# One transformer-style layer in fp32: first four projection blocks worked row by row, output norm four rows at a time

**Trace summary.** One profiled execution on the slowest core, in us unless ns is written; L12 is line 12 of the kernel. 1 busy time (PEld: TensorE's weight loads), 2 busy tenths in 40 slices (PEclk: granted clock), 3 DMA queues, 4 the chain that ended last, 5 costly groups with the idle time before them and its releaser, 6 DMA issues.

```text
span 2184.3 us, 39777 instructions
## 1 busy us (share of the span) xinstructions
PE 2118.1 (97%) x15845; PEld 2067.0 (95%) x15845; DVE 731.5 (33%) x1142; ACT 752.0 (34%) x898; POOL 1432.8 (66%) x1100
## 2 busy tenths in 40 slices
PE   6999999989999999999999899999999999999995
PEld 5988999989999998999999899999999999999995
DVE  4557444476332322425633631111000111111224
ACT  4353333334422221333333543333333333333331
POOL 5765754556844442577877677777777777777773
PEclk9999999999999998999999999999999999999998
DMA  6654644444533332457754344444444444444442
GB/s 211 205 166 138 193 168 152 156 145 151 176 125 113 113 116 78 133 191 251 249 202 145 125 146 146 151 154 146 148 149 153 146 148 148 154 149 143 150 150 86
DMA packets 118886, 336.75 MB, mean 154 GB/s; under 512 B 14197, under 2 KB 46301, under 8 KB 118146
## 3 DMA queue, kind: packets, MB, share of 16 engines
q1 hardware_dynamic: 101842, 313.18, 44.2%
q10 hardware_dynamic: 16944, 22.15, 2.8%
HBM read 311.41 MB, written 23.88 MB: 153 GB/s over the span
## 4 chain that ended last, share of the span: by engine, by line
PE 76%; issue 11%; POOL 11%; DVE 2%; POOLq 0%; ACT 0%; DVEq 0%
PE bank L1383 22%; PE bank L1385 21%; PE bank L1384 21%; POOL w_lo L1363 11%; PE bank L563 3%; PE bank L1449 2%; PE bank L1451 2%; PE bank L1450 2%; PE bank L389 1%; PE bank L1474 0%; PE bank L1475 0%; PE bank L1478 0%; PE bank L657 0%; DVE arena L1170 0%; PE bank L667 0%
## 5 line engine op out<-in xcount | busy, mean ns | idle before, releaser
L1363 POOL TENSOR_TENSOR w_lo<-w_raw,w_hi 128x512 fp32r<-128x512 f32 (+1 forms) x1096 | 1432.6, 1332 | 718.0 <-ACT w_hi L1682 366.6
L1383 PE MATMUL bank<-x_hi,w_hi 128*128 128x320 f32 x3296 | 1037.1, 315 | 29.8 <-POOL w_lo L1363 29.6
L1384 PE MATMUL bank<-x_lo,w_hi 128*128 128x320 f32 x3296 | 1024.1, 311 | 0.0
L1385 PE MATMUL bank<-x_hi,w_lo 128*128 128x320 f32 x3296 | 1023.9, 311 | 0.0
L1383 PEld LDWEIGHTS bank<-x_hi,w_hi 128*128 128x128 f32 x3296 | 624.2, 189 | 40.3 <-issue 31.5
L1384 PEld LDWEIGHTS bank<-x_lo,w_hi 128*128 128x128 f32 x3296 | 624.4, 189 | 1.4
L1385 PEld LDWEIGHTS bank<-x_hi,w_lo 128*128 128x128 f32 x3296 | 624.2, 189 | 0.0
L1607 ACT ACTIVATE w_hi<-w_raw 128x1024 fp32r<-128x1024 f32 (+1 forms) x314 | 324.6, 1035 | 412.2 <-PE bank L1385 386.8
L1682 ACT ACTIVATE w_hi<-w_raw 128x1024 fp32r<-128x1024 f32 x180 | 188.6, 1057 | 464.6 <-PE bank L1385 413.7
L1383 PE MATMUL bank<-a_hi,w_hi 128*128 128x320 f32 x704 | 217.4, 309 | 0.0
L1384 PE MATMUL bank<-a_lo,w_hi 128*128 128x320 f32 x704 | 217.4, 309 | 0.0
(11 more groups left out here) (340 smaller groups left out, 1497.3 us busy)
## 6 DMA issues: line engine op xcount, KB each, us to landing
w_raw<-in_w_f SPq DMA_DIRECT2D x212, 512.0 KB, 3.9
w_raw<-in_w_fi SPq DMA_DIRECT2D x176, 512.0 KB, 3.6
w_raw<-in_w_fo SPq DMA_DIRECT2D x64, 512.0 KB, 3.5
front_scratch<-ev ACTq DMA_DIRECT2D x106, 160.0 KB, 2.2
w_raw<-in_w_br SPq DMA_DIRECT2D x32, 512.0 KB, 4.4
w_raw<-in_w_o SPq DMA_DIRECT2D x32, 512.0 KB, 3.6
arena<-front_scratch SPq DMA_DIRECT2D x24, 640.0 KB, 5.6
w_raw<-in_w_fo SPq DMA_DIRECT2D x32, 384.0 KB, 3.1
```

The source lines that it names most:

```text
L1363: low = nc.gpsimd.tensor_tensor(w_lo[:, q % RING, c0:c1], w_raw[:, q % RING, c0:c1], w_hi[:, q % RING, c0:c1].bitcast(F32), ALU.subtract)
L1383: pe.matmul(out, wh, hi[:, k0 + k, :], start=first and k == 0, stop=False)
L1384: pe.matmul(out, wh, lo[:, k0 + k, :], start=False, stop=False)
L1385: mm = pe.matmul(out, wl, hi[:, k0 + k, :], start=False, stop=last and k == tiles - 1)
```

**Timings so far.**

- time, median of three runs: 2185.98 us (2185.12 to 2186.93)
- the profiled execution's own time: 2186.07 us
- its span: 2184.3 us
- PE busy: 2118.1 us (97%)
- POOL, ACT, DVE busy: 1432.8, 752.0, 731.5 us
- bytes moved: 336.75 MB, 154 GB/s on average
- w_lo on POOL, 128 x 512: 1332 ns each, 1096 of them

**Task.**

```python
def layer(x):
    h = rmsnorm(x, norm_pre_mix)
    z = h @ w_in                          # 42 blocks of 128 columns, and 4 x 2048 columns of gates
    y = [rglru(z), gmlp(z), rwkv7(z), mlstm(z)]          # 512 wide each, with carried states
    merged = sum(sigmoid(z_gate[n]) * (y[n] @ w_branch[n]) for n in range(4))
    x = x + rmsnorm(merged @ w_out, norm_post_mix)
    hf = rmsnorm(x, norm_pre_ffn)
    g, u = split(hf @ w_ff_in, 2)
    ff = (silu(g) * u) @ w_ff_out
    return x + rmsnorm(ff, norm_post_ffn), states

def rmsnorm(x, g):
    return x / sqrt(mean(x * x) + 1e-6) * g
```

**Modification.** Start: x comes in six transfers (rows 0-1, 2-3, 4-5, 6-7, 8-11, 12-15), and the first weight piece is issued on ACT's queue ahead of the constants. The first eight pieces hold other tiles than before: pieces 0 to 5 each hold two rows k of all four blocks, pieces 6 and 7 the last four rows of two blocks each. PE goes through them row by row into four banks; for piece 0 it runs all eight w_hi x_hi products, then the w_hi x_lo ones, then the w_lo x_hi ones, with a wait ahead of each group. The squares of x are made on ACT two rows at a time between the other work, and DVE adds them into a PSUM bank one row at a time, in place of one reduction. An early ScalarE instruction on spare data stands ahead of the first wait for x.

End: ACT multiplies the rows of `mix` by the gain while the last blocks run. After rstd, DVE copies it to PSUM, scales rows 0 to 11 four at a time from SBUF into PSUM and adds them back four at a time; GpSimd does rows 12 to 15, two at a time, both steps, and SyncE sends those out. The eight PSUM banks become two tensors of four banks. Apart from that some semaphores are shared by several users (left out below).

```diff
         mix = sb("mix", [P, KD, T], c=p2)
         p2.close()
-        def psum(i):
-            return ctx.enter_context(nc.psum_tensor(f"bank{i}", [P, 512], F32))
-
-        G = [psum(i) for i in range(4)]
-        M = [psum(4 + i) for i in range(4)]
+        banks_g = ctx.enter_context(nc.psum_tensor("banks_g", [P, 4 * 512], F32))
+        banks_m = ctx.enter_context(nc.psum_tensor("banks_m", [P, 4 * 512], F32))
+        G = [banks_g[:, 512 * i:512 * i + 512] for i in range(4)]
+        M = [banks_m[:, 512 * i:512 * i + 512] for i in range(4)]
         class Views:
...
         LEAD = 16
+        def rows4(x, k, n=4):
+
+            return x[:, k:k + n, :]
+
+        def rstd_rows(x, n=4):
+
+            return x.unsqueeze(1).broadcast_to([P, n, T])
+
+        X_PARTS = ((0, 2), (2, 4), (4, 6), (6, 8), (8, 12), (12, 16))
+
+        def first_tiles(p):
+
+            if p < 6:
+                return [(k, b, 2 * b + k - 2 * p) for k in (2 * p, 2 * p + 1) for b in range(4)]
+            return [(12 + k, b, 4 * (b % 2) + k) for b in (2 * p - 12, 2 * p - 11) for k in range(4)]
+
+        def first_source(p):
+
+            if p < 6:
+                return a["w_f"][0:4, :, p * 256:p * 256 + 256].rearrange("b p n -> p b n"), 4
+            return a["w_f"][2 * p - 12:2 * p - 10, :, 1536:2048].rearrange("b p n -> p b n"), 2
+
         def branches_out(eng, n):
...
                             low = nc.gpsimd.tensor_tensor(w_lo[:, q % RING, c0:c1], w_raw[:, q % RING, c0:c1],
                                                           w_hi[:, q % RING, c0:c1].bitcast(F32), ALU.subtract)
                         low.then_inc(S("w_lo_made"), 1)
+
+            pool.wait_ge(S("ff_scaled"), KD)
+            pool.wait_ge(S("rstd_kept"), 1)
+            for n, k in enumerate((12, 14)):
+                nc.gpsimd.tensor_tensor(rows4(mix, k, 2), rows4(mix, k, 2), rstd_rows(rstd[:, :], 2),
+                                        ALU.mult).then_inc(S("y_more_scaled"), 1)
+                pool.wait_ge(S("y_more_scaled"), n + 1)
+                nc.gpsimd.tensor_tensor(rows4(xres, k, 2), rows4(xres, k, 2), rows4(mix, k, 2),
+                                        ALU.add).then_inc(S("y_more"), 1)
         @block.tensor
         def _(pe):
...
                         front_block(i + block // 4, b, i * 8 + (p0 + 2 * j))
+            def first_product(w, x, tile, start=False, stop=False):
+                k, b, t = tile
+                return pe.matmul(G[b][:, 0:T], w[:, t * P:t * P + P], x[:, k, :], start=start, stop=stop)
+
             for b in range(4):
-                front_block(0, b, 2 * b, halves_made="x_lo_made" if b == 0 else None)
-                if b == 1:
+                pe.wait_ge(S(f"evac{b}"), 1)
+            pe.wait_ge(S("w_hi_made"), 1)
+            pe.wait_ge(S("x_hi_made"), 2)
+            for tile in first_tiles(0):
+                first_product(w_hi[:, 0], x_hi, tile, start=tile[0] == 0)
+            pe.wait_ge(S("x_lo_made"), 2)
+            for tile in first_tiles(0):
+                first_product(w_hi[:, 0], x_lo, tile)
+            pe.wait_ge(S("w_lo_made"), RING + 1)
+            for tile in first_tiles(0):
+                mm = first_product(w_lo[:, 0], x_hi, tile)
+            mm.then_inc(S("w_used"), 1)
+            for p in range(1, 8):
+                pe.wait_ge(S("w_lo_made"), p + (RING + 1))
+                for tile in first_tiles(p):
+                    pe.wait_ge(S("x_lo_made"), tile[0] + 1)
+                    first_product(w_hi[:, p % RING], x_hi, tile)
+                    first_product(w_hi[:, p % RING], x_lo, tile)
+                    mm = first_product(w_lo[:, p % RING], x_hi, tile, stop=tile[0] == KD - 1)
+                mm.then_inc(S("w_used"), 1)
+                if p == 5:
+                    pe.wait_ge(S("con_in"), 16)
                     sum_squares("x")
             front_turns(8, LEAD // 8 - 1)
             front_done = [LEAD]
...
                 return ap.rearrange("a p n -> (a p) n")
             sp.dma_start(vec[:, :], a["vec"]).then_inc(S("vec_in"), 16)
-            for h in range(2):
-                sp.dma_start(xin[:, 8 * h:8 * h + 8, :], a["x"][:, 8 * h:8 * h + 8, :]).then_inc(S(f"x_in{h}"), 16)
-            front_done = [0]
+            def first_load(p):
+                src, n = first_source(p)
+                sp.wait_ge(S("w_lo_made"), p + 1)
+                sp.dma_start(w_raw[:, p % RING, :].rearrange("p (b n) -> p b n", b=n), src
+                             ).then_inc(S(f"w_raw_in{p % RING}"), 16)
+
+            for n, (k0, k1) in enumerate(X_PARTS):
+                sp.dma_start(xin[:, k0:k1, :], a["x"][:, k0:k1, :]).then_inc(S(f"x_in{n}"), 16)
+                if 0 < n < 4:
+                    first_load(n)
+            for p in range(4, 8):
+                first_load(p)
+            front_done = [8]
             def front_sp(level):
                 for p in range(front_done[0], min(level, NFRONT)):
...
                         c0 = sum(OUT_TILES[:q % 3]) * P
                         load(i * 12 + (FF0 + h * (FFIN + FFOUT) + FFIN + q), q,
                              one(a["w_fo"][bass.ds(i * 4 + (h * KD + q // 3), 1), :, c0:c0 + OUT_TILES[q % 3] * P]))
+            for n, k in enumerate((12, 14)):
+                sp.wait_ge(S("y_more"), n + 1)
+                sp.dma_start(rows4(a["y"], k, 2), rows4(xres, k, 2)).then_inc(S("y_more_out"), 16)
+            sp.wait_ge(S("y_more_out"), 32)
         @block.scalar
         def _(act):
-
-            split_early = (AHEAD, AHEAD + 1, AHEAD + 2)
...
                 nc.scalar.activation(rstd[:, :], M[0][:, 0:T], ACT.Sqrt, scale=1.0 / D,
                                      bias=V("eps6")).then_inc(S("norm_std"), 1)
-            act.dma_start(con[:, :], a["con"]).then_inc(S("con_in"), 16)
+            src, n = first_source(0)
+            act.dma_start(w_raw[:, 0, :].rearrange("p (b n) -> p b n", b=n), src).then_inc(S("w_raw_in0"), 16)
+            act.wait_ge(S("dve_order"), 1)
+            nc.scalar.activation(ev[:, 0, 0:1], small[:, 0:1], ACT.Copy)
             act.wait_ge(S("vec_in"), 16)
             def first_split(p):
-                act.wait_ge(S(f"w_raw_in{p}"), 16)
-                act.wait_ge(S("w_used"), p + 1)
-                nc.scalar.activation(w_hi[:, p, :], w_raw[:, p, :], ACT.Copy).then_inc(S("w_hi_made"), 1)
-
-            for k in range(KD):
-                act.wait_ge(S(f"x_in{k // 8}"), 16)
-                nc.scalar.activation(x_hi[:, k, :], xin[:, k, :], ACT.Copy, scale=V("g_pre", k)).then_inc(S("x_hi_made"), 1)
-                if k in (3, 7):
-                    first_split(k // 4)
-            nc.scalar.activation(xsq[:, :, :], xin[:, :, :], ACT.Square).then_inc(S("x_sq"), 1)
-            first_split(2)
-            for p in range(AHEAD, 6):
                 act.wait_ge(S(f"w_raw_in{p % RING}"), 16 * (p // RING + 1))
                 act.wait_ge(S("w_used"), p + 1)
                 nc.scalar.activation(w_hi[:, p % RING, :], w_raw[:, p % RING, :], ACT.Copy).then_inc(S("w_hi_made"), 1)
+
+            def first_high(j):
+                act.wait_ge(S(f"x_in{j if j < 4 else 2 + j // 2}"), 16)
+                for k in (2 * j, 2 * j + 1):
+                    nc.scalar.activation(x_hi[:, k, :], xin[:, k, :], ACT.Copy, scale=V("g_pre", k)).then_inc(S("x_hi_made"), 1)
+
+            def first_square(j):
+                nc.scalar.activation(xsq[:, 2 * j:2 * j + 2, :], xin[:, 2 * j:2 * j + 2, :], ACT.Square).then_inc(S("x_sq"), 1)
+
+            for j in range(5):
+                first_high(j)
+                first_split(j)
+                if j == 2:
+                    act.dma_start(con[:, :], a["con"]).then_inc(S("con_in"), 16)
+            first_square(0)
+            first_square(1)
+            first_high(5)
+            first_square(2)
+            first_split(5)
+            first_square(3)
+            first_high(6)
+            first_square(4)
+            first_split(6)
+            first_high(7)
+            first_square(5)
+            first_split(7)
+            first_square(6)
+            first_square(7)
+            first_split(8)
             root("x")
             def front_out(use, b, row, gates):
...
             for b in range(4):
                 nc.scalar.nop().then_inc(S(f"ev_out{b}"), 16)
-            front_turns(0, LEAD // 8, False)
-            front_done = [LEAD]
-
-            stored_blocks = [LEAD // 2]
+            stored_blocks = [0]
             def store_blocks(upto):
                 for block in range(stored_blocks[0], upto):
                     front_out(block // 4, block % 4, slice(block, block + 1), block >= NZ)
                 stored_blocks[0] = max(stored_blocks[0], upto)
+
+            for p in range(6, LEAD):
+                first_split(p + AHEAD)
+                if p == 8:
+                    store_blocks(2)
+                elif p > 8 and p % 2:
+                    store_blocks(p // 2)
+            front_done = [LEAD]
```

(116 more changed lines are left out.)

**Outcome.** Run time stayed within half a per cent, down by 0.48%.

The changed kernel takes 2175.33 us, the median of six runs (2173.2 to 2178.73), against 2185.72 us before in the same comparison: a ratio of 0.9952, 95% interval 0.9942 to 0.9961. That is 10.4 us less. Forecast were 16.8 us less (2169.2 us, range 2166 to 2174), so the direction held, and the time lies 1.3 us above the range.

The account below looks back on a forecast made before the run. PE, busy 97% of the span, was taken as the bound, so only its standstills could yield: 9.5 + 3.6 - 0.5 = 12.6 us early, 4.2 at the end; 2185.98 - 12.6 - 4.2 = 2169.2 us, range 2166 to 2174.

Parts of the forecast that it names:

- Start, 9.5 us: Before PE's first matmul: with two rows of x and piece 0 coming first, PE begins 9.5 us earlier than 17.75.
- The early waits for w_lo, 3.6 us, go: PE's later early waits, 3.6 us, vanish: w_lo of a piece (2.9 us) is quicker than its 24 products (3.5 us).
- The first 16 products take 2.4 us or more and roughly cover w_lo: In piece 0 on PE: 16 products at 0.15 us each roughly cover POOL's 2.9 us of making w_lo.
- 0.5 us given back for new small waits: PE's early stretch: new small waits cost 0.5 us, leaving 12.6 us net before the end's gain.
- The squares queue on ACT behind splits that wait for transfers: Way to not faster: norm's sum after piece 5 slips some 17 us, time 2186; chances 0.03 within 0.2%, 0.01 slower.
- Nothing downstream absorbs it: Behind the early stretch: the mixers follow PE's count of pieces, so the 12.6 us net should reach the end.
- End, 4.2 us: After PE's last matmul: scaling and adding 16 rows falls from 14.0 to 9.5 us; root perhaps 0.3 later; gain 4.2.

**Why the prediction was right about the direction and missed the size.**

The main cause of the outcome is an earlier start of PE: its first matmul runs at 8.47 us in place of 17.75, as two rows of x and the first piece of weights come before the rest. With x in two transfers again PE began at 10.9, so 2.4 of the 9.3 us come from the small transfers; the rest, from the weights issued ahead of x, the order by rows and first products that need no w_lo, was not taken apart. The second cause is a shorter end, 19.4 us behind the last evacuation in place of 23.8. What keeps the sum at 10.4 us rather than 16.8 is that PE, now early, waits 4.06 us for the sum of squares of x behind piece 5 and then loses 1.5 us at half clock. (Block 4 is below the first block behind the four that are worked row by row; when it leaves PSUM marks how far PE has come.)

- *Start, 9.5 us.* Right: 17.75 - 8.47 = 9.3 us.
- *The early waits for w_lo, 3.6 us, go.* Right: before block 4 is done none is left in the trace of the changed kernel.
- *The first 16 products take 2.4 us or more and roughly cover w_lo.* They cover it, at a price: they took 4.4 us (8.47 to 12.87), at about 0.27 us each. The kernel before also had slow matmuls at its start (10 of them, 2.8 us where 1.5 would do); the changed one loses 0.7 us more by this.
- *0.5 us given back for new small waits.* This is the step that failed. Given back were 4.06 us of waiting for the norm's sum and 1.5 us of clock behind it, 5.6 in place of 0.5. With the sum's matmul moved from behind piece 5 to behind piece 6 alone, the wait was 0.5 us and the kernel took 2170.1 us, 5.2 us less, and 16.2 us less than the kernel before (2186.28 in that comparison): near the 16.8 forecast, so the other terms held in sum, though not each by itself. With matmuls that nobody reads put into the wait, so that only the clock was kept, block 4 was out 1.8 us earlier, 1.5 of them by the clock.
- *The squares queue on ACT behind splits that wait for transfers.* The forecast named this as its way to fail, and priced it only as a slip of 17 us that would cost everything. A slip came, but of 1.1 us only (sum ready at 35.88, before at 34.82); the wait is there because PE came to the sum at 31.97 in place of 36.21. The forecast moved PE and left the sum where it was. What holds the sum back: ACT stood 3.59 us before the split of piece 4 with the squares behind it, and seven additions on DVE (4.1 us) still followed the last x_lo row. With the squares and additions placed earlier, the sum came 1.6 us sooner and DVE had hardly a gap, so the order on ACT is only part of it; the time (2174.2 us) showed no clear gain.
- *Nothing downstream absorbs it.* Right: block 4 is out 6.8 us earlier (59.22 to 52.45), and the last evacuation comes 8.5 us earlier.
- *End, 4.2 us.* Right in size: 4.4 us in the traces, and with the old end put back the kernel took 2179.5 us, 4.2 us more, and 24.2 us in place of 19.4 behind the last evacuation. The six operations of 1280 columns took 1.48 to 1.50 us, as estimated at 1.5; the root is delayed by 0.4 us, forecast as 0.3, though not by the scaling of the last row itself: it is ACT's table load (1.28 us) behind that scaling. GpSimd ends 2.3 us before DVE.

The sum by the traces at block 4: -9.3 (start) - 3.6 (w_lo) + 4.1 (sum) + 1.5 (clock) + 0.7 (slow first products) = -6.6 us, measured -6.8. Another 1.8 us come up to the last evacuation, in part from two later waits for w_lo (6.2 in place of 8.2 us); this was not followed. The remaining distance between the traces' 12.9 and the medians' 10.4 us is for the most part that the profiled execution was the quickest of six, 2.1 us below their median.

On the end, the Trainium skill, page "SBUF — State Buffer", section "Who interferes with whom", says that a VectorE instruction with two inputs in SBUF contends with a GpSimd instruction that reads SBUF, and that one with at most one SBUF input (outside the two-port modes) does not. The trace agrees, though not in every row: the operations of 1280 columns with one input in PSUM took 1.48 to 1.50 us while GpSimd worked and 1.48 after it had ended, while rows of x_lo, with both inputs in SBUF, took 0.55 us before GpSimd began and between 0.58 and 1.58 us beside its w_lo, seven of them in a row 1.57 or 1.58.

**What to carry to other kernels.**

When an engine that is the bottleneck is let start earlier, every side input that it awaits in its first stretch has to be summed up again: here the norm's sum, which the row by row order did not hurry (ready at 35.9 us, before at 34.8), became the new wait. Put such a side result as late in the program as its readers allow (one piece later gave 5.2 us), and look at what the work that feeds it is queued behind: with the squares ahead of a wait for weights the sum came 1.6 us sooner, though the time showed no clear gain. A wait of TensorE costs its length and can bring, behind it, a stretch at half clock (1.5 us here, after 4.06 us): price the first as certain and the second as possible.

**What the runs showed of the hardware that was not expected.**

After a wait of 4.06 us the granted clock fell to 0.50 (1.2 GHz) until 40.2 us, 1.5 us lost; with waits of 2.8 us (old end put back) and 2.5 us (squares earlier) the mean from 36.0 to 40.2 us was 0.69 and 0.70, so it fell there too. With a wait of 0.5 us, or with matmuls put into the wait, it stayed at 1.00.

The length of a wait alone does not decide it. In the kernel before, PE stood 2.74 us for the w_lo of a piece and went on at full clock, though 2.5 us were enough with the squares placed earlier. The first matmul behind that wait, and the busy time with the number of instructions of PE, PEld, DVE, ACT and POOL in the stretch that follows, the granted clock (1.00) behind them:

```profile
29.10 0.39 PE L1383 MATMUL bank<-x_hi,w_hi 128*128 128x320 f32 x1 [2.74 <-POOL w_lo L1363]
```

```profile
30.00:36.00 6.00, 6.00 (x43) 6.00 (x42) 4.81 (x1) 0.51 (x1) 5.96 (x6) 1.00 0.68 220
```

What sets the two cases apart no run here shows. The Trainium skill, page "TensorE: Matmul & The Clock Gate", section "What's actually happening", tells of two states, a throttled default and a full one that activity releases; the two levels in these rows agree.

At the very start the first matmuls lie 0.27 us apart, as they do later at a granted clock of 0.50, though the stretch from 8.4 to 12.87 us is shown with 1.00; there the spacing tells more than the column.
